# Starting the multi-scale pooling on GpSimd during the branch-gate products

### What does this kernel compute?

```python
h = _rmsnorm(x, g_norm1) * (1 + scale1) + shift1            # 640 tokens x 1024
# one projection: q, k, v, o (1024 each), 32 mLSTM gates, 512 pooling columns u, g_a, g_b (1024 each)
x += gate1 * W_out(sig(g_a) * P_a(mLSTM_bidir(h)) + sig(g_b) * P_b(MultiScalePool(h)))
x += gate2 * HierMoE(h2)

def _pool_branch(u, w_pool_grp, pool_scale, rows):
    for gi, w in enumerate((2, 4, 8, 16)):
        ug = uf[..., gi * 128:(gi + 1) * 128]
        if rows is None:
            pooled = _pool_1d(ug, w)                        # 128 context tokens
        else:
            pooled = _pool_2d(ug.reshape(B, rows, 64, 128), w).reshape(B, T, 128)   # 8 x 64 latent grid
        outs.append(pooled - ug)
    ...
```

### What was edited?

GpSimd's pooling no longer waits for the 42 gate products. It waits for the four sums (`g_sum`, 4) and then for each block of `U`. Its buffers move to the room of the mLSTM gate tiles (`gA`, `gB`, `gC`, `gOne`, `negM`) and of `hn`, so VectorE waits for the end of the pooling (`s_pool`) before it works on the gates, and `gOne` is set to one afterwards. The bias row `vb` is loaded eight chunks of weights earlier or more, the row `mrow` moves into the room of `U`, and the waits for the spilled `U` (`d_pool`) move accordingly. In ScalarE's loop over the six groups, the first high halves of the next group are made ahead of the copy of the current group's first product (`upart`).

```diff
-        mrow = at("mrow", 172.75, [P, 512])
+        mrow = at("mrow", 185, [P, 512])
...
-        XP = [at(f"XP{i}", 152 + 2.5 * i, [P, GR, GW + 2 * PAD]) for i in range(2)]
-        RP = [at(f"RP{i}", 157 + 3.75 * i, [P, 2 * GR - 1, GW]) for i in range(2)]
-        CP = [at(f"CP{i}", 164.5 + 0.625 * i, [P, TC + 2 * PAD]) for i in range(2)]
-        rcnt = at("rcnt", 166, [P, T])
+        XP = [at(f"XP{i}", 192.75 + 2.5 * i, [P, GR, GW + 2 * PAD]) for i in range(2)]
+        RP = [at(f"RP{i}", 197.75 + 3.75 * i, [P, 2 * GR - 1, GW]) for i in range(2)]
+        rcnt = at("rcnt", 129, [P, T])
+        CP = [at(f"CP{i}", 174 + 0.625 * i, [P, TC + 2 * PAD]) for i in range(2)]
...
-                if c == AT_V + 1:
+                if c == qk_at(4):
                     sp.wait_ge(d_const, 16)
                     sp.wait_ge(d_pool, 16 * (NG + 1))
...
-            gp.memset(gOne[:, :], 1.0).then_inc(s_init, 1)
-            gp.wait_ge(g_mm, PRODUCTS * N_GE)
+            gp.wait_ge(g_sum, 4)
             for g, w in enumerate(WIN):
...
             gp.dma_start(uscr, U[:, :, :]).then_inc(d_pool, 16)
+            gp.memset(gOne[:, :], 1.0).then_inc(s_init, 1)
+            gp.wait_ge(g_mm, PRODUCTS * N_GE)
             gp.memset(Vt[:, :, :, DH:V1], 1.0).then_inc(s_init, 1)
             gp.wait_ge(d_rows, 32)
-            gp.wait_ge(s_modT, 6)
...
             for j in range(N_GE):
-                act.wait_ge(g_mm, PRODUCTS * j + 1)
-                act.activation(upart[j % 2][:, :], ps[:, sum_bank(j, 0), 0:HALF], ACT.Copy)\
-                   .then_inc(g_ev, 1)
                 if j < N_GE - 1:
                     pair_hi_a(j + 1)
                 else:
                     split_hi(qk_at(0), QH[0])
+                act.wait_ge(g_mm, PRODUCTS * j + 1)
+                act.activation(upart[j % 2][:, :], ps[:, sum_bank(j, 0), 0:HALF], ACT.Copy)\
+                   .then_inc(g_ev, 1)
...
+                if j == 3:
+                    act.wait_ge(d_pool, 16 * (NG + 1))
                 block_qk(2 * j)
...
             split_lo(qk_at(1), QH[1], QL[1])
+            dve.wait_ge(s_pool, 1)
             dve.wait_ge(s_gate, 3)
```

More of the change, by code:

```diff
@@ L824, in _ @@
             act.wait_ge(s_mst, 2)
-            act.wait_ge(d_pool, 16 * (NG + 1))
             st.do(act.activation(mrows[:, :], ps[0:64, 6, 0:P], ACT.Copy))
@@ L1353, in _ @@
             dve.wait_ge(m_done, 2)
-            dve.wait_ge(d_pool, 16 * (NG + 1))
             for v, b in ((2, 24), (3, 40)):
@@ L1372, in _ @@
             dve.wait_ge(d_const, 32)
-            dve.wait_ge(s_init, 2)
             def mask_maxima(h):
```

### What did one profiled run look like?

The page is one execution under the profiler, slowest core; times in us unless marked ns, Lnnn a source line. Parts: engine busy times, 40 slices in busy tenths (PEclk is TensorE's granted clock), DMA queues, the critical chain, the costliest instruction groups (busy, mean ns, idle before and its releaser), DMA issues.

```text
span 974.8 us, 14017 instructions
## 1 busy us (share of the span) xinstructions
PE 939.5 (96%) x5566; PEld 827.3 (85%) x5566; DVE 670.5 (69%) x847; ACT 495.2 (51%) x656; POOL 136.3 (14%) x141
## 2 busy tenths in 40 slices
PE   2999999999999999999999999989999999999986
PEld 1799998888888899999999998868888888888862
DVE  5388753770114278889464465369999999999998
ACT  5575433121222255766322232246787788787863
POOL 0000008991000011100000000011111111111100
PEclk9999999999999999999999999979999999999999
DMA  9812447455652144434392236148999999999964
GB/s 378 319 53 88 155 139 259 179 222 223 237 204 87 49 101 138 117 132 149 107 347 91 79 127 262 66 173 353 421 422 403 423 420 417 413 411 414 399 278 164
DMA packets 39200, 229.50 MB, mean 235 GB/s; under 512 B 4288, under 2 KB 4480, under 8 KB 18528
## 3 DMA queue, kind: packets, MB, share of 16 engines
q1 hardware_dynamic: 26496, 180.25, 47.3%
q0 software_dynamic: 10048, 41.70, 12.2%
q10 hardware_dynamic: 2592, 6.66, 1.8%
HBM read 205.94 MB, written 22.66 MB: 235 GB/s over the span
## 4 chain that ended last, share of the span: by engine, by line
PE 91%; DVE 4%; DMA 3%; ACT 1%; issue 1%; SPq 0%; DVEq 0%; POOLq 0%; ACTq 0%
PE ps L1895 85%; PE ps L1951 2%; PE ps L2420 1%; DMA h2scr<-ht 1%; DMA xT<-in_x 1%; PE ps L2448 1%; DMA raw<-in_wst 1%; PE ps L1940 1%; PE ps L2262 0%; PE ps L2163 0%; DVE rowA L1850 0%; DVE xr L1853 0%; DVE xr L1857 0%; PE ps L2339 0%; DMA rowB<-yscr 0%
## 5 line engine op out<-in xcount | busy, mean ns | idle before, releaser
L1136 DVE TENSOR_TENSOR wlo<-raw,whi 128x2048 fp32r<-128x2048 f32 x23 | 53.6, 2328 | 90.2 <-ACT whi L686 90.2
L1895 PE MATMUL ps<-hhi,whi 128*128 128x320 f32 x480 | 111.4, 313 | 0.0
L1895 PE MATMUL ps<-hlo,whi 128*128 128x320 f32 x480 | 109.4, 309 | 0.0
L1895 PE MATMUL ps<-hhi,wlo 128*128 128x320 f32 x480 | 109.4, 309 | 0.0
L686 ACT ACTIVATE whi<-raw 128x2048 fp32r<-128x2048 f32 x23 | 44.0, 1912 | 106.4 <-PE ps L1895 65.9
L1895 PEld LDWEIGHTS ps<-hhi,whi 128*128 128x128 f32 x480 | 80.0, 188 | 13.0 <-issue 8.4
L1895 PEld LDWEIGHTS ps<-hlo,whi 128*128 128x128 f32 x480 | 80.3, 188 | 0.0
L1895 PEld LDWEIGHTS ps<-hhi,wlo 128*128 128x128 f32 x480 | 80.3, 188 | 0.0
L1706 DVE TENSOR_TENSOR olo<-raw,ohi 128x2048 fp32r<-128x2048 f32 x32 | 72.3, 2286 | 3.9 <-ACT ohi L1040 3.9
L1706 DVE TENSOR_TENSOR wlo<-raw,whi 128x2048 fp32r<-128x2048 f32 x31 | 70.3, 2288 | 4.8 <-ACT whi L1040 4.7
L1040 ACT ACTIVATE whi<-raw 128x2048 fp32r<-128x2048 f32 x32 | 61.3, 1917 | 19.0 <-PE ps L1895 19.0
(11 more groups left out here) (421 smaller groups left out, 2367.0 us busy)
## 6 DMA issues: line engine op xcount, KB each, us to landing
raw<-in_wexp SPq DMA_DIRECT2D x64, 1024.0 KB, 9.2
raw<-in_wst SPq DMA_DIRECT2D x60, 1024.0 KB, 5.9
eraw<-in_wexp SPq DMA_DIRECT2D x32, 1024.0 KB, 9.0
nm<-negscr POOLq DMA_DIRECT2D x8, 640.0 KB, 7.2
wib<-wiscr POOLq DMA_DIRECT2D x8, 512.0 KB, 6.3
thscr<-gout ACTq DMA_DIRECT2D x12, 320.0 KB, 5.0
TH<-thscr POOLq DMA_DIRECT2D x3, 1280.0 KB, 6.7
xT<-in_x SPq DMA_DIRECT2D x4, 640.0 KB, 7.1
```

The source lines that it names most:

```text
L1136: dve.tensor_tensor(lo[:, :], raw[s][:, :], f32(hi[:, :]), ALU.subtract)\
L1895: return nc.tensor.matmul(out, lhsT, rhs, start=start, stop=stop)
```

### What were the times without the change?

| what | time |
|---|---|
| median of 3 runs | 977.73 us |
| the profiled execution | 976.64 us, span 974.8 us, granted clock 0.989 |
| TensorE busy in the span | 939.5 us (96%) |
| VectorE, ScalarE, GpSimd busy | 670.5, 495.2, 136.3 us |
| chain that ended last | 91% TensorE, 4% VectorE, 3% DMA |
| the four sums `Tsum` done on VectorE | 60.79 us |
| first matmul of the gate products | 69.41 us |
| first operation of the mLSTM gates on VectorE (L1275) | 153.63 us |

### What was expected?

TensorE was taken to set the pace, fed by VectorE. A 2.6 us stall from VectorE's slowed operations, little slack in the next group and perhaps 0.5 us from ScalarE's copy made 4 to 5 us: 982 us, range 976.5 to 991.

### Did it help?

Run time went up by 0.84%.

The changed kernel takes 986.22 us (median of 9 runs, 984.64 to 992.01); the kernel before took 978.95 us beside it (9 runs, 976.4 to 980.9). The ratio is 1.0084, with a 95% interval of 1.0064 to 1.0103, so the change costs about 8 us (7.3 us between the medians). In a later comparison, beside the last experiment, the same two kernels gave 988.93 us (5 runs) and 977.96 us (9 runs), ratio 1.0113 (1.0095 to 1.0131). The profiled execution of the changed kernel is a long one: 990.13 us, span 988.3 us.

The account below looks back on a forecast made before the run.

Parts of the forecast that it names:

- TensorE has no gap there, so nothing can be gained: From 60 to 150 us TensorE has no idle time; the pooling's old place, about 79 us, delays no matmul.
- Some twenty VectorE operations lose 0.2 us each until 82 us, 4 us in all, and the stall comes to 4 to 5 us: Between 61 and 82 us: 4 us lost against a 1.4 us margin, 2.6 us stalling TensorE; whole stall 4 to 5 us.
- After 100 us VectorE has 20 us to spare and catches up: From 100 to 150 us VectorE, busy 29.99 of 50 us, was to make up its delay from 20 us to spare.
- The copy on ScalarE, now made after the splitting, adds half a microsecond: In ScalarE's loop over the groups, the copy moved behind the splitting was to add perhaps half a microsecond.
- The pooling ends near 150 us, in time for the gates: Pooling on GpSimd, stretched to 85 or 95 us, ends just before the gate logarithms want its buffers at 153.6 us.
- GpSimd alone gives way: Strongest opposing case: beside the pooling VectorE keeps its pace, pooling ends in time, and the kernel stays at 978 us.

Follow-up runs that it names:

- the last experiment: The changed kernel with nine matmuls, their results thrown away, put into TensorE's two waits at the start of the second group; 987.58 us.

### Why was the prediction right in its direction and short in its size?

The forecast was 982 us, from a stall of 4 to 5 us; measured are 986.22 us against 978.95, a ratio of 1.0084, so about 8 us. The main cause is the one it named, and it is shown: GpSimd's reading operations hold up VectorE's operations with two inputs in SBUF, and VectorE then feeds TensorE too late. With GpSimd's copies, sums and products replaced by memsets of the same tiles, at the same place, the kernel took 979.36 us (ratio 1.0008, interval 0.9998 to 1.0018). The stage of the gate products, measured between two fixed steps of the chain of waits, took 101.39 us then, instead of 111.05 with the change and 101.42 before it.

- **TensorE has no gap there, so nothing can be gained: right.** TensorE was busy 40.00 of 40 and 50.00 of 50 us in the stretch that the pooling moved into. The pooling's old place, beside the q and k blocks, delayed no matmul; leaving it gave nothing back. VectorE's gate operations did get faster there (the first one from 1.60 to 0.47 us), off the path.

- **Some twenty VectorE operations lose 0.2 us each until 82 us, 4 us in all, and the stall comes to 4 to 5 us: about right up to 100 us, in part by luck.** The low halves of the second group of seven products ended at 82.03 us before and at 89.49 after, and the stage began 1.51 us later, which leaves 5.9 us. ScalarE's new order (the copy of a group's first product behind the next high halves), put alone into the kernel before, moved them by 0.7 us (81.58 us, in a stage that began 1.15 us earlier); the other 5.2 us is contention. A 128x1536 subtraction took 2.79 us instead of 1.75, three of 128x1280 took 6.91 instead of 4.29. In the later of the two profiled executions of the changed kernel, in which the granted clock stayed at 1.00, TensorE issued 243 matmuls from 60 to 100 us instead of 275; at 0.146 us each that is 4.7 us. The luck is in the parts: the delay was 5.9 us and not 4, and the third group, for which the forecast kept some of its stall, waited only 0.38 us.

- **After 100 us VectorE has 20 us to spare and catches up: this step failed.** From 100 to 150 us TensorE issued 308 matmuls instead of 343 in the same execution: another 5.1 us, which the sum had put at nothing, and with which the stage came out 9.7 us longer (111.14 us). The 20 us were an average over a stretch in which the work for the gate products ends: before the change the last low halves were done at 128.5 us, and only 5.4 us of VectorE's idle time lay ahead of that:

```profile
core 0: us, DVE busy (x), PEclk, DMA share, GB/s
100.00:128.50 28.50, 23.14 (x32) 1.00 0.43 140
128.50:150.00 21.50, 6.85 (x12) 1.00 0.53 173
```

They were also counted at undisturbed durations. Beside the pooling one group's operations with both inputs in SBUF went from 2.29 + 1.75 + 4 x 0.69 = 6.8 us to 2.75 + 2.32 + 1.11 + 1.02 + 1.13 + 1.04 = 9.4 us. In the first profiled execution, from the first weight sum of one group to that of the next and with idle time taken off, VectorE's work took 11.4, 12.9, 11.2 and 15.5 us, where TensorE takes 84 x 0.146 = 12.3 us for a group. VectorE was not the slower engine in every group, but it had no spare time left on the whole, so the delay made at the start was never won back: its busy time in 100 to 150 us rose from 29.99 to 41.53 us, and TensorE waited again at 127, 130 and 143 us, the first two inside the group of 15.5 us.

- **Where the pooling starts decides most of it.** Started 21 us later, when the first group of products is done, it costs 0.15% (interval 0 to 0.3%; 979.45 us) instead of 0.84%. VectorE's work beside it was hardly shorter (12.9, 10.6 and 13.0 us for a group), and yet TensorE waited 0.9 us in all, since the dense start-up work was done undisturbed and VectorE kept a lead. So the longer operations alone do not make the loss; they make it together with the delay at the start. The disturbance is not gone; it is paid out of the lead and of VectorE's pauses behind the last group.

- **The copy on ScalarE, now made after the splitting, adds half a microsecond: of that size in the changed kernel's stage, nothing in the time.** With ScalarE's old order put back, the stage of the changed kernel was 1.0 us shorter (110.04 us, one execution) and the time 985.83 us; with the new order alone in the kernel before nothing changed (978.98 us, ratio 1.0).

- **The pooling ends near 150 us, in time for the gates: right.** It ended at 151.53 us, and even an end at 164.76 us, in the run with the later start, with 7.84 us of waiting on VectorE, stalled no matmul.

- **"GpSimd alone gives way", the way to no change: refuted.** Both give way: the pooling grew from 79 to 89 us, and VectorE's operations by 0.3 to 0.65 us each.

The Trainium skill, in "SBUF — State Buffer", section "Who interferes with whom", says that a VectorE instruction with two SBUF inputs contends with a GpSimd instruction that reads SBUF and not with one that only writes it. The traces agree on both halves: a 128x1280 subtraction of 1484 ns took 2136 ns beside reading operations and 1482 ns beside memsets.

What stays open: the medians put the loss at 7.3 us in one comparison and 11.0 us in the other, the stage at 9.6 and 9.7 us. The rest of the span, behind the stage, took 823.0 to 828.0 us in the eight profiled executions, in no order by change (824.3 us in the kernel before, 827.8 in the same kernel with ScalarE's order alone, 826.6 and 828.0 with the change, 823.0 with the change and throwaway matmuls in two of TensorE's waits). Whether that alone sets the two medians apart is not shown.

### What carries over to other kernels?

An engine that looks idle is not free room. Before work is moved beside a feeder of the bottleneck, the feeder's durations have to be taken as they are under the new neighbour, and its idle time counted only where it comes ahead of the work that is needed: of 20 us here, 5.4 did. A delay at the start is then won back only if spare time remains, and beside the pooling VectorE's 11.2 to 15.5 us for a group left none against TensorE's 12.3. If work must be moved there, let the feeder get its lead first (the later start cost 0.15%), or give the neighbour operations that do not read the same memory.

### What did the runs show of the hardware?

GpSimd's memsets disturbed VectorE not at all: a 128x2048 subtraction took 2283 ns beside them, 2292 ns alone and 2748 ns beside GpSimd's reading operations. An operation with one input can be held up too: with the pooling at its old place, a 16x640 TENSOR_SCALAR took 1.60 us beside a product on GpSimd, and 0.47 us with GpSimd idle.

After a wait of 2.63 us the granted clock of TensorE fell to its lower level for some 7 us in one execution of the changed kernel; in another, after a wait of the same 2.63 us, it stayed at 1.00. With ScalarE's old order put back it fell for some 3 us behind waits of 1.91 and 1.84 us. The fall in the changed kernel cost the stage nothing (111.05 and 111.14 us), since TensorE had to wait for VectorE in either case: here a half clock on the engine that waits was no loss of its own.
